# Unread TensorE products ahead of the first projection: 13 in fp32 replaced by 7 in fp32 and 82 in fp32r of several shapes

**Trace summary.** One profiled execution on the slowest core, in us unless ns is written; L12 is line 12 of the kernel. 1 busy time (PEld: TensorE's weight loads), 2 busy tenths in 40 slices (PEclk: granted clock), 3 DMA queues, 4 the chain that ended last, 5 costly groups with the idle time before them and its releaser, 6 DMA issues.

```text
span 2707.0 us, 37694 instructions
## 1 busy us (share of the span) xinstructions
PE 2676.2 (99%) x14549; PEld 2589.0 (96%) x14549; DVE 1729.9 (64%) x3699; ACT 921.2 (34%) x1932; POOL 237.0 (9%) x180
## 2 busy tenths in 40 slices
PE   9999999999999999999999999999999999999999
PEld 7989999999999999999999999999999998899998
DVE  8975898865566665555665664756866636472645
ACT  5464434453432122443321233532112425211113
POOL 4432515230000000000000000000000000000000
PEclk9999999999999999999999999999999999999999
DMA  9857989877566666565666666566666676466665
GB/s 329 318 192 272 361 333 364 324 276 297 187 230 231 231 233 232 206 253 202 230 228 235 231 226 254 193 220 227 229 233 231 213 285 145 171 240 231 233 232 203
DMA packets 125117, 660.59 MB, mean 244 GB/s; under 512 B 22010, under 2 KB 22654, under 8 KB 55182
## 3 DMA queue, kind: packets, MB, share of 16 engines
q1 hardware_dynamic: 111150, 628.29, 64.3%
q10 hardware_dynamic: 13792, 29.92, 3.4%
HBM read 533.04 MB, written 125.11 MB: 243 GB/s over the span
## 4 chain that ended last, share of the span: by engine, by line
PE 92%; DVE 4%; ACT 2%; DMA 1%; issue 1%; POOL 0%; SPq 0%; DVEq 0%; ACTq 0%; POOLq 0%
PE proj L673 29%; PE proj L674 28%; PE proj L675 28%; PE m L673 1%; PE m L674 1%; PE m L675 1%; DMA w_split<-w_kept 1%; PE m L857 1%; PE m L890 1%; PE m L891 0%; PE m L851 0%; PE m L868 0%; DMA w_raw<-in_w_units 0%; PE m L719 0%; DVE cv L1848 0%
## 5 line engine op out<-in xcount | busy, mean ns | idle before, releaser
L673 PE MATMUL proj<-h_split,w_split 128*128 128x416 f32 x2704 | 969.7, 359 | 4.1 <-DVE h_split L1782 1.9
L674 PE MATMUL proj<-h_split,w_split 128*128 128x416 f32 x2704 | 947.2, 350 | 0.0
L675 PE MATMUL proj<-h_split,w_split 128*128 128x416 f32 x2704 | 942.1, 348 | 0.0
L673 PE MATMUL proj<-f_split,w_split 128*128 128x416 f32 x1536 | 549.9, 358 | 10.3 <-POOL w_split L657 3.1
L674 PE MATMUL proj<-f_split,w_split 128*128 128x416 f32 x1536 | 539.2, 351 | 0.0
L675 PE MATMUL proj<-f_split,w_split 128*128 128x416 f32 x1536 | 536.1, 349 | 0.0
L673 PEld LDWEIGHTS proj<-h_split,w_split 128*128 128x128 f32 x2704 | 507.3, 188 | 15.3 <-issue 5.7
L675 PEld LDWEIGHTS proj<-h_split,w_split 128*128 128x128 f32 x2704 | 508.2, 188 | 9.9
L674 PEld LDWEIGHTS proj<-h_split,w_split 128*128 128x128 f32 x2704 | 508.6, 188 | 3.5 <-issue 1.4
L673 PEld LDWEIGHTS proj<-f_split,w_split 128*128 128x128 f32 x1536 | 288.9, 188 | 26.1 <-issue 6.1
L1825 DVE SCALAR_TENSOR_TENSOR cv<-a_ext,vecs,cv 128x416 f32<-128x416 f32 (+1 forms) x480 | 304.9, 684 | 0.0
(11 more groups left out here) (308 smaller groups left out, 2285.5 us busy)
## 6 DMA issues: line engine op xcount, KB each, us to landing
w_split<-w_kept SPq DMA_DIRECT2D x430, 1024.0 KB, 4.8
w_kept<-w_split SPq DMA_DIRECT2D x108, 1024.0 KB, 6.6
w_raw<-in_w_units SPq DMA_DIRECT2D x216, 256.0 KB, 4.8
x_resid<-in_x ACTq DMA_DIRECT2D x5, 1664.0 KB, 12.5
out_y<-x_resid ACTq DMA_DIRECT2D x8, 832.0 KB, 7.7
rows<-in_x ACTq DMA_DIRECT2D x4, 832.0 KB, 7.0
w_raw<-in_x ACTq DMA_DIRECT2D x3, 832.0 KB, 8.7
qkv<-in_p ACTq DMA_DIRECT2D x5, 416.0 KB, 5.3
```

The lines of the kernel that those rows point to most:

```text
L673: mm(dst, w_hi, a_hi, start=first, stop=False)
L674: mm(dst, w_hi, a_lo, start=False, stop=False)
L675: return mm(dst, w_lo, a_hi, start=False, stop=last)
```

**Old kernel.**

| | before |
|---|---|
| time, median of 3 executions | 2707.1 us (2706.59 to 2707.52) |
| span of the profiled execution | 2707.0 us |
| PE (TensorE matmul) busy | 2676.2 us, 99% |
| DVE (VectorE) busy | 1729.9 us, 64% |
| ACT (ScalarE) busy | 921.2 us, 34% |
| POOL (GpSimd) busy | 237.0 us, 9% |
| first product of `two_groups` starts at | 20.33 us |

**Reference program.**

```
h = rmsnorm(x, g_mix_pre)
z = h @ w_in                              # GLU value and gate, q, k, v, o, two gates
a = z_value * sigmoid(z_gate) -> causal depthwise conv (31) -> group norm -> silu
hm = chunkwise mLSTM(q, k, v, gates) -> layer norm -> * sigmoid(o)
x = x + rmsnorm(concat(a, hm) @ w_out)
f = causal depthwise conv (3) of (rmsnorm(x) @ w_up) -> gelu * gate
x = x + rmsnorm(f @ w_down)
x = x + (p @ w_ple) * sigmoid(rmsnorm(x) @ w_ple_gate)
return x and the new states
```

**Modification.** GpSimd fills the first four pairs of tiles of `f_split` (128 x 3328 elements, a region that nothing reads before it is written again much later) with 0.5 ahead of its first other work. TensorE runs seven fp32 products in place of eight, waits for the fill, and then runs 40 unread fp32r products ahead of `norm_total`; behind `norm_spread` it runs 42 unread fp32r products in place of five fp32 ones. They differ in width (512, 416, 320, 256, 208), in the place of the operands, in the bank, in the weight columns, in whether they add up, and in whether the moving operand is one column read over and over.

```diff
+        s_unread = signal("s_unread", 0)
...
+            nc.gpsimd.memset(f[:, 0:4, :, :].bitcast(F32), 0.5).then_inc(s_unread.sem, 1)
             for r in range(1, SPLITS):
                 if r not in SPLIT_ON_VECTOR:
                     low_part(r, r)
...
-            for _ in range(8):
+            for _ in range(7):
                 mm(m0[:, 0:T], stack[:, 0:P], stack[:, :], start=True, stop=True)
+            filled = f[:, 0:4, :, :].rearrange("p k s t -> p (k s t)")
+            fixed = filled[:, 5 * T:5 * T + P]
+
+            def unread(count, width=T, at=0, apart=0, banks=(m0,), columns=P, add=False, one=False):
+
+                for n in range(count):
+                    weights = filled[:, 5 * T + apart * (n % 2):5 * T + apart * (n % 2) + columns]
+                    moving = filled[:, at:at + 1].to_broadcast((P, width)) if one else filled[:, at:at + width]
+                    mm(banks[n % len(banks)][0:columns, 0:width], weights, moving, start=not add or n == 0,
+                       stop=not add or n == count - 1)
+
+            pe.wait_ge(s_unread.sem, 1)
+            unread(8)
+            unread(8, width=512)
+            unread(8, width=256)
+            unread(8, apart=512)
+            unread(8, banks=(m0, m1))
             norm_total(0, 0, sums=m5)
             norm_spread(0, 0, bank=m2)
-            for _ in range(5):
-                mm(m0[:, 0:T], stack[:, 0:P], stack[:, :], start=True, stop=True)
+            unread(6, at=4)
+            unread(8, add=True)
+            unread(8, columns=36)
+            unread(8, one=True)
+            unread(6, width=208)
+            unread(6, width=320)
             two_groups(0, False, 0, h, lambda n: pe.wait_ge(s_h.sem, s_h.done(0, n + 1)))
```

**Forecast.** TensorE was taken to bound the front and almost the whole run; unread products ahead of the norm and behind the spread delay the first real product about 7.1 us, little given back later, giving 2714.2 us, range 2711.0 to 2717.5.

**Effect.** New time over old: 1.0017, so close to no change.

The changed kernel takes 2711.83 us (median of 13 executions, 2710.54 to 2714.3), the kernel before, run beside it, 2707.52 us (2704.09 to 2711.22). The ratio is 1.0017, with a 95% interval of 1.0010 to 1.0025: 4.6 us slower, between 2.7 and 6.8. That is clear of zero, and by size it straddles 0.2%. The two medians differ by 4.3 us. The profiled execution after has a span of 2712.2 us against 2707.0, 5.2 us more. Its time was 2714.02 us: wherever an execution has both a time and a span, the time is 1.8 us longer, so the span of 2707.0 us of before stands for a time of about 2708.8 us and isn't itself the number to set beside the median.

What follows compares the result with a forecast made beforehand.

Steps and rivals of the forecast that it cites:

- That TensorE's front bounds the run and a delay there reaches the end: Whole run: whatever stands between TensorE's instructions before the first real product shifts the end, unless a later wait swallows it.
- That the unread stream, not the data, sets the start of the norm: Ahead of norm_total: its input is ready at 13.22 us, but unread products hold TensorE until 17.9, 4.7 us late.
- The start of the 40 products: Ahead of the norm: seven fp32 products at 0.70 us each end near 10.5 us; the fill ends before that.
- The 40 products: Ahead of the norm: 24 of 416 columns, 8 of 512, 8 of 256 take 7.3 us, ending near 17.9.
- From the norm's sum to the second stream: Norm's sum and spread on TensorE: from about 17.9 us to the spread's end near 20.2.
- The 42 products: Behind the spread: 7.2 us against 5.16 before, ending near 27.4 us, past the first tile of h at 24.9.
- A clock that falls among the fp32r products: Front, behind the norm: the clock may hold; if it falls for the same 3 us, about 1.5 us is added.
- The sum: End of the front: the first real product starts about 7.1 us later than its 20.33 us.
- The rival that block 0's mixing stage swallows the delay that is TensorE's alone: Around 110 to 180 us, VectorE's chain or raw weights swallow that delay and more: 2710.5 us; chance of within 0.2%, 0.18.

**Why the prediction was right, and where its terms were off.**

The main cause of the 4.6 us is the length of the unread work: TensorE runs its instructions in order, and 40 unread fp32r products stand ahead of the norm's sum, whose input was ready at 13.2 us and which now starts at 16.78, and 42 ahead of the first real product, which starts at 25.71 us instead of 20.33. The forecast had this mechanism and this sign. Its point, 2714.2 us, lies 2.4 us above the measured 2711.83, which is 0.8 us inside the lower end of its range. With 14 and 24 fp32r products of 416 columns in their place, so that the first real product started at 20.07, the kernel took 1.0000 of the time before (0.9991 to 1.0009). With the 40 doubled to 80 it started 14.1 us late and the time was 1.0054 (1.0041 to 1.0068).

- **That TensorE's front bounds the run and a delay there reaches the end.** Right: with twice the products ahead of the norm, the 14.1 us at the front gave 14.6 in the time (11.1 to 18.4). Traces alone don't show it: against one profile of the kernel before, the changed kernel is 5.2 us late near 2680 us, for 5.4 us lost at the front, against the other 2.6.
- **That the unread stream, not the data, sets the start of the norm.** Right. The waits turned round: TensorE's 1.97 us of idle time ahead of the sum are gone, and ScalarE's wait for TensorE there grew from 2.15 to 6.0 us.
- **The start of the 40 products, forecast at 10.5 us.** In the changed kernel's trace it was 9.14. The seven fp32 products took 6.78 us to the last record's end, as their pace doubled at 6.3 us; in the kernel before it had doubled at about 8.3. In three experiments with the same seven products the fp32r ones behind them started at 10.04, 10.25 and 10.50 us. So the forecast fits these three, and the changed kernel was traced in an execution whose clock rose earliest of all eight traces. The term is spread over more than a microsecond by that moment, of which the forecast took one trace's. While TensorE still idled ahead of the sum, nobody saw this spread; now it is on the path.
- **The 40 products, forecast at 7.3 us by their columns.** They took 7.64 us (9.14 to 16.78), and 80 took 14.97. Close.
- **From the norm's sum to the second stream, forecast at 2.3 us.** Mis-sized: it took 1.72 (16.78 to 18.50). The clock didn't fall, and the spread's transposes ran in 0.57 us instead of 0.82; and the next products start before the last transpose's record ends (18.73), as in the trace of before (15.29 against 15.50), where the forecast counted to that end. It named the held clock as possible but reckoned the spread at the old pace.
- **The 42 products, forecast at 7.2 us and past the tile of h.** Right: 7.21 us (18.50 to 25.71), with the tile complete at 23.70.
- **A clock that falls among the fp32r products for 1.5 us.** It didn't fall in the changed kernel. It did where only the 42 were new and TensorE had again idled 1.89 us ahead of the norm: granted 0.57 over 14 to 18 us, and 8.4 us for the 42, 1.2 more.
- **The sum.** 7.1 us of delay was forecast at the first product, 5.38 was traced; the difference is 1.1 us up to the norm (1.4 by the early rise of the clock less 0.3 of longer products) and 0.6 behind it. The early rise was luck of the traced execution, and it doesn't explain the median: with the 40 products started at 10.0 to 10.5 us, as in the three experiments, the first real product would be an estimated 6.3 to 6.7 us late, against a measured 4.6 us (2.7 to 6.8). The interval holds both values; whether some 2 us are taken back further on or it is scatter stays open. Slower by over 0.2% was called the most likely outcome, with 0.80, and didn't come by the measured 0.17%, though its interval (0.10% to 0.25%) reaches over that bound.
- **The rival that block 0's mixing stage swallows the delay that is TensorE's alone.** Not shown, and not excluded in full. The kernel before took 181.4 and 183.9 us for the stretch with that stage in two executions, a difference in which a small loss is lost to sight; with the stream ahead of the norm doubled nothing sizeable went missing. A fixed loss of one to two microseconds stays possible: with only the 42 products behind the spread new, the first real product came 2.95 us later and the ratio was 1.0005 (0.9996 to 1.0014), about 1 us.

No cost of what was multiplied shows: with 18 fp32 products on zeros ahead of the norm and 10 behind the spread, and no fp32r one, the first real product started at 27.05 us and the ratio was again 1.0017 (1.0008 to 1.0026).

On the clock's rise, the Trainium skill, page "TensorE: Matmul & The Clock Gate", part 1, states that the point of change depends on when the first matmul falls in a period that doesn't restart with the kernel, and so moves from run to run. The traces agree that it moves: the first weight load at full pace stands at 6.3 us in one execution and at 9.1 in another, for the same products started at 2.8. The same page, section "Back-to-back issue gap", gives N / 2.4 + 2.5 ns as the isolated gap between products at full clock, by which one of 416 columns would take an estimated 176 ns; the trace has 100 us / 529 = 189 ns for these fp32r products, each with its own weight load, and the measurement decides.

**What to carry to other kernels.**

Unread products that keep TensorE busy are free only while they end before the data they stand ahead of; count them against the time at which each wait would have ended (13.2 and 20.2 us here), and leave room for the microsecond or two by which the clock's rise moves. With 14 and 24 of them the kernel lost nothing, with 40 and 42 it lost 4.6 us, and with 80 ahead of the norm 14.6: where TensorE bounds the run, what delays the reduction at its front is found again in the end time. And holding the clock through the front pays nothing if the real products already ran at full clock before: look for a stretch of real work at half clock first.

**What the runs showed of the hardware.**

- The granted clock of the windows reads 1.00 from the start, also where TensorE ran at half pace. Window of the kernel before from 3 to 6 us, and from 9 to 11:

```profile
3.00:6.00 3.00, 3.00 (x5) 1.58 (x6) 0.00 (x0) 0.39 (x2) 0.00 (x0) 1.00 0.99 404
9.00:11.00 2.00, 2.00 (x7) 0.94 (x5) 1.70 (x3) 1.92 (x5) 0.00 (x0) 1.00 1.06 408
```

  Five matmuls in 3 us and seven in 2, of one shape. The pace of equal instructions (weight loads 0.70 us apart, then 0.35) tells which of the two levels it is here, the row doesn't.
- What the falls of the clock withheld: 1.7 us of full clock in the front (3.4 us at half), 1.7 around 108 us in one trace, and 3.4 or 5.1 around 190 us, with the kernel before showing 3.4 once and 5.1 once. Each fall followed an idle time of TensorE, of 1.97, 1.49 and 3.11 us.
- A GpSimd fill of 128 x 3328 fp32 elements took 2.87 us, 0.86 ns for each of the 3328 in a partition, against 1.37 us for its subtraction of 128 x 512, 2.7 ns each.
